# Third block: receptance, gate and query columns computed for the image rows alone

**Trace summary.** One profiled execution on the slowest core, in us unless ns is written; L12 is line 12 of the kernel. 1 busy time (PEld: TensorE's weight loads), 2 busy tenths in 40 slices (PEclk: granted clock), 3 DMA queues, 4 the chain that ended last, 5 costly groups with the idle time before them and its releaser, 6 DMA issues. The chain is left out here.

```text
span 2274.2 us, 35998 instructions
## 1 busy us (share of the span) xinstructions
PE 2064.7 (91%) x15718; PEld 1272.4 (56%) x15718; DVE 793.3 (35%) x1634; ACT 501.8 (22%) x1024; POOL 124.4 (5%) x126
## 2 busy tenths in 40 slices
PE   6989999999999999999998988899998998588886
PEld 3545568854445648874444867885578743322222
DVE  1474322211185323320235355436345502411112
ACT  2223321110113413210121332222331200111111
POOL 0000000000000000000000011000002100011111
PEclk9999999999999999999999878889998999799999
DMA  6351325534343235342301000101110045298995
GB/s 258 145 208 54 148 111 222 218 134 166 113 185 128 111 148 228 149 161 110 141 37 75 3 2 3 32 20 47 74 40 3 9 183 223 78 379 346 381 366 194
DMA packets 34237, 320.39 MB, mean 141 GB/s; under 512 B 6881, under 2 KB 9321, under 8 KB 13218
## 3 DMA queue, kind: packets, MB, share of 16 engines
q1 hardware_dynamic: 28610, 310.57, 34.9%
q0 software_dynamic: 5472, 7.52, 1.0%
HBM read 332.49 MB, written 14.77 MB: 153 GB/s over the span
## 5 line engine op out<-in xcount | busy, mean ns | idle before, releaser
L525 ACT ACTIVATE arena<-pair 128x512 f32<-128x512 f32 (+5 forms) x340 | 181.5, 547 | 707.3 <-PE pair L899 170.6
L1276 PE MATMUL pair<-arena,weight_ring 128*128 128x256 f32 x1408 | 310.5, 383 | 2.9 <-ACT arena L799 2.9
L899 PE MATMUL pair<-weight_ring,arena 128*128 128x512 f32 (+1 forms) x640 | 277.0, 586 | 19.2 <-issue 11.4
L1276 PEld LDWEIGHTS pair<-arena,weight_ring 128*128 128x128 f32 x1408 | 269.7, 192 | 43.8 <-issue 6.8
L899 PEld LDWEIGHTS pair<-weight_ring,arena 128*128 128x128 f32 x640 | 122.9, 195 | 155.7 <-issue 150.2
L1322 PE MATMUL pair<-weight_ring,arena 128*128 128x512 f32 x352 | 151.5, 592 | 3.1 <-DVE arena L1296 3.1
L1296 DVE SCALAR_TENSOR_TENSOR arena<-pair,columns,arena 128x255 f32<-128x255 f32 (+1 forms) x176 | 76.8, 478 | 201.8 <-ACT arena L1287 200.2
L2829 PE MATMUL pair<-arena 128*64 128x512 f32 x300 | 92.9, 686 | 25.8 <-DMA arena<-experts_in 16.1
L1322 PEld LDWEIGHTS pair<-weight_ring,arena 128*128 128x128 f32 x352 | 66.8, 190 | 86.7 <-issue 83.2
L1582 PEld LDWEIGHTS pair<-arena 64*64 64x64 f32 x3584 | 112.7, 141 | 3.8 <-issue 3.3
L1582 PE MATMUL pair<-arena 64*64 64x64 f32 x3584 | 114.6, 225 | 0.0
(11 more groups left out here) (505 smaller groups left out, 2641.9 us busy)
## 6 DMA issues: line engine op xcount, KB each, us to landing
weight_ring<-stream SPq DMA_DIRECT2D x85, 2048.0 KB, 7.3
arena<-experts_in SPq DMA_DIRECT2D x17, 2048.0 KB, 15.6
weight_ring<-experts_in SPq DMA_DIRECT2D x15, 2048.0 KB, 14.1
weight_ring<-experts_out SPq DMA_DIRECT2D x9, 2048.0 KB, 17.8
arena<-experts_out SPq DMA_DIRECT2D x7, 2048.0 KB, 19.7
weight_ring<-stream SPq DMA_DIRECT2D x4, 1024.0 KB, 4.9
arena<-rows_in SPq DMA_DIRECT2D x1, 3264.0 KB, 21.7
weight_ring<-stream SPq DMA_DIRECT2D x2, 1152.0 KB, 5.0
```

The lines of the kernel that those rows point to most:

```text
L525: copy_act = lambda dst, src: nc.scalar.activation(dst, src, ACT_F.Copy)
L899: last = mm(bank[b][:, 0:n], hT[:, k, m * P:(m + 1) * P], w[:, k * n:k * n + n], start=(j == 0), stop=(j == KD - 1))
L1276: last = mm(bank[b][:, j * S:(j + 1) * S], w[:, at:at + P], hT[:, k, :], start=(k == 0), stop=(k == KD - 1))
```

**Timings so far.**

| | us |
|---|---|
| median of 3 runs | 2281.31 (2279.49 to 2281.41) |
| profiled execution: span | 2274.2 |
| TensorE (PE) busy in the span | 2064.7 (91%) |
| VectorE (DVE) busy | 793.3 (35%) |
| ScalarE (ACT) busy | 501.8 (22%) |
| RWKV projections (L1396), first to last start of a product | 1085.7 to 1223.1 |
| conv projections (L1975), first to last start of a product | 1535.6 to 1660.6 |

**Computes.**

```python
def mixing_sublayer(u_lat, u_ctx, ...):
    a_lat, b_lat, gates_lat = split(u_lat @ w_in)
    a_ctx, b_ctx, gates_ctx = split(u_ctx @ w_in)
    oa_ctx, state_a = run_a(a_ctx, zeros_a)      # oa_ctx, ob_ctx are not read again
    ob_ctx, state_b = run_b(b_ctx, zeros_b)
    oa_lat, _ = run_a(a_lat, state_a)
    ob_lat, _ = run_b(to_col_major(b_lat, rows), state_b)
    return merge_branches(gates_lat, oa_lat, to_row_major(ob_lat, rows), ...)

# run_b, RWKV-7: r, k, v (512 columns each), w_lo, a_lo, g_lo (128 each), each after a token shift
#   cols = cols + (bidir_shift(cols) - cols) * mu
#   s   = s * w + (s a) b^T + v k^T      state: no r, no gate
#   y   = s r                            output: r; later times gate = sigmoid(g_lo) @ g2
# run_a, gated DeltaNet: q, k, v (512 each) = silu(depthwise_conv(qkv)), q and k l2-normed
#   s   = a (1 - b k k^T) s + b k v^T    state: no q
#   o   = s^T q                          output: q
```

**Modification.** Receptance (part 0) is projected and shifted for tiles 2 and 3 alone; of part 3 the context tiles make the first 256 columns of 384 (not the gate's 128). The first product in the rounds is therefore part 2 of tile 0. In the DeltaNet the four query tiles (0 to 3) are projected, copied, convolved, squared and summed for tokens 256 to 511 alone.

```diff
--- before.py
+++ after.py
@@ -1385,15 +1385,20 @@
             PARTS = {0: (0, 512), 1: (512, 512), 2: (1024, 512), 3: (1536, 384)}
             part_mark, x_turned = {}, []
 
+            def used_columns(s, seq):
+
+                return 2 * P if s == 3 and seq == 0 else PARTS[s][1]
+
             def project(T, s, w):
-                at, n = PARTS[s]
+                at, wide = PARTS[s]
+                n = used_columns(s, T // 2)
                 b = turn(4)
                 take(b)
 
                 def products():
                     for k in range(KD):
                         left = uT[:, k, T * P:(T + 1) * P] if T < 2 else uC[:, k, (T - 2) * P:(T - 1) * P]
-                        last = mm(bank[b][:, 0:n], left, w[:, k * n:k * n + n], start=(k == 0), stop=(k == KD - 1))
+                        last = mm(bank[b][:, 0:n], left, w[:, k * wide:k * wide + n], start=(k == 0), stop=(k == KD - 1))
                     return last
                 p = pe_after(products, *(ctx_turned if T < 2 else [m_uC]))
                 o, v = bc[:, T, at:at + n], bank[b][:, 0:n]
@@ -1402,9 +1407,10 @@
                 else:
                     part_mark[T, s] = out_dve(b, lambda: nc.vector.tensor_copy(o, v), p)
 
-            def shift(s):
-                at, n = PARTS[s]
-                for seq in range(2):
+            def shift(s, seqs=(0, 1)):
+                at = PARTS[s][0]
+                for seq in seqs:
+                    n = used_columns(s, seq)
                     both = []
                     for i in range(2):
                         b = turn(4)
@@ -1486,7 +1492,7 @@
 
             def squash():
                 nc.scalar.activation(bc[:, :, 1536:1664], bc[:, :, 1536:1664], ACT_F.Tanh)
-                return nc.scalar.activation(bc[:, :, 1792:1920], bc[:, :, 1792:1920], ACT_F.Sigmoid)
+                return nc.scalar.activation(bc[:, 2:4, 1792:1920], bc[:, 2:4, 1792:1920], ACT_F.Sigmoid)
             a_low = act_after(squash, shifted[3])
 
             def key_sums():
@@ -1499,7 +1505,7 @@
             a_keysums = act_after(lambda: nc.scalar.activation(rsk, rsk, ACT_F.Sqrt), m_keysums)
             m_rsk = dve_after(lambda: nc.vector.reciprocal(rsk, rsk), a_keysums)
             w0, w2 = open_slab(), open_slab(1)
-            project(0, 0, w0)
+            project(0, 2, w2)
             low_turned = []
             for T in range(T2):
                 b = 4 + T
@@ -1521,18 +1527,15 @@
             u_done = []
 
             def other_products():
-                project(1, 0, w0)
-                yield
-                for T in range(2):
-                    project(T, 2, w2)
-                    yield
+                project(1, 2, w2)
                 u_done.append(1)
+                yield
                 for T in (2, 3):
                     project(T, 0, w0)
                     if T == 3:
                         close_slab()
                     yield
-                yield from shift(0)
+                yield from shift(0, (1,))
                 for T in (2, 3):
                     project(T, 2, w2)
                     if T == 3:
@@ -1962,6 +1965,10 @@
             K_BACK = ((0, 0), (1, 0), (4, 0), (5, 0), (2, 1), (3, 1), (6, 2), (7, 2))
             finished, out_of, tapped, smoothed, summed = {}, {}, {}, {}, {}
 
+            def first_token(i):
+
+                return S if i < 4 else 0
+
             def project(j, w):
                 nonlocal zz_mark
                 i, b = CONV_ORDER[j], CONV_BANKS[j % 3]
@@ -1972,7 +1979,8 @@
                             PE.wait_ge(u_back[part], 32 if part == 0 else 16)
                         if i < 12:
                             at = ((j - 2 * (j > 9)) % 4 * KD + k) * P
-                            last = mm(bank[b][:, :], w[:, at:at + P], uT[:, k, :], start=(n == 0), stop=(n == KD - 1))
+                            last = mm(bank[b][:, first_token(i):T2 * P], w[:, at:at + P], uT[:, k, first_token(i):T2 * P],
+                                      start=(n == 0), stop=(n == KD - 1))
                         else:
                             m = i - 12
                             last = mm(bank[b][:, :], uT[:, k, S + m * P:S + m * P + P], w[:, 512 * k:512 * k + 512],
@@ -1980,8 +1988,9 @@
                     return last
                 p = pe_after(products, *(prepared_all if j < 2 else rwkv_end if j == 2 else [out_of[CONV_ORDER[j - 3]]]))
                 if i < 12:
-                    out_of[i] = act_after(lambda: copy_act(raw[:, i, :, 2:S + 2], bank[b][:, :].rearrange("p (a b) -> p a b", a=2)),
-                                          p, *rwkv_end)
+                    f = first_token(i) // S
+                    out_of[i] = act_after(lambda: copy_act(
+                        raw[:, i, f:2, 2:S + 2], bank[b][:, f * S:2 * S].rearrange("p (a b) -> p a b", b=S)), p, *rwkv_end)
                 else:
                     out_of[i] = act_after(lambda: nc.scalar.activation(zz[:, i - 12, :], bank[b][:, :], ACT_F.Silu), p)
                     z4 = zz[:, i - 12, :].rearrange("p (h n) -> p h n", h=4)
@@ -1990,27 +1999,29 @@
 
             def taps(i):
                 def fn():
-                    o = cv[:, i, :].rearrange("p (a b) -> p a b", a=2)
+                    f = first_token(i) // S
+                    o = cv[:, i, f * S:2 * S].rearrange("p (a b) -> p a b", b=S)
                     tap = lambda j: col("gconv", 1, 12 * j + i)
-                    link(nc.vector.tensor_scalar(o, raw[:, i, :, 0:S], tap(0), None, ALU.mult))
+                    link(nc.vector.tensor_scalar(o, raw[:, i, f:2, 0:S], tap(0), None, ALU.mult))
                     for j in range(1, 5):
-                        last = nc.vector.scalar_tensor_tensor(o, raw[:, i, :, j:S + j], tap(j), o, ALU.mult, ALU.add)
+                        last = nc.vector.scalar_tensor_tensor(o, raw[:, i, f:2, j:S + j], tap(j), o, ALU.mult, ALU.add)
                         if j < 4:
                             link(last)
                     return last
                 tapped[i] = dve_after(fn, out_of[i], pads)
 
                 def smooth():
-                    last = nc.scalar.activation(cv[:, i, :], cv[:, i, :], ACT_F.Silu)
+                    here = slice(first_token(i), T2 * P)
+                    last = nc.scalar.activation(cv[:, i, here], cv[:, i, here], ACT_F.Silu)
                     if i < 8:
                         link(last)
-                        last = nc.scalar.activation(squares[:, i, :], cv[:, i, :], ACT_F.Square)
+                        last = nc.scalar.activation(squares[:, i, here], cv[:, i, here], ACT_F.Square)
                     return last
                 smoothed[i] = act_after(smooth, tapped[i])
 
             def sums(i):
                 def fn():
-                    for T in range(T2):
+                    for T in range(first_token(i) // P, T2):
                         last = mm(bank[2 if i >= 4 else 1][:, 8 * T + i:8 * T + i + 1], squares[:, i, P * T:P * T + P], one_col,
                                   start=True, stop=True)
                     return last
@@ -2031,9 +2042,10 @@
                 taps(CONV_ORDER[-1])
 
             def inverse_root(at):
-                part = rs[:, :, at:at + 4]
+                first = first_token(at) // P
+                part = rs[:, first:T2, at:at + 4]
                 m = dve_after(lambda: nc.vector.tensor_scalar(
-                    part, bank[2 if at else 1][:, 0:8 * T2].rearrange("p (t n) -> p t n", n=8)[:, :, at:at + 4], EPS, None, ALU.add),
+                    part, bank[2 if at else 1][:, 8 * first:8 * T2].rearrange("p (t n) -> p t n", n=8)[:, :, at:at + 4], EPS, None, ALU.add),
                     summed[at + 3])
                 a = act_after(lambda: nc.scalar.activation(part, part, ACT_F.Sqrt), m)
                 yield
```

More of the change, by code:

```diff
@@ L1523, in other_products @@
             def other_products():
-                project(1, 0, w0)
+                project(1, 2, w2)
+                u_done.append(1)
                 yield
-                for T in range(2):
-                    project(T, 2, w2)
-                    yield
-                u_done.append(1)
                 for T in (2, 3):
```

**Forecast.** TensorE was taken to bound both changed stages: 36 us of its work removed, less 6 us lost to waits, gives 30 us off and 2251 us, range 2243 to 2262 us.

**After the run.** Run time went down by 1.2%.

The changed kernel takes 2250.81 us (median; 2250.41 to 2254.72 in 4 runs) against 2280.4 us (2275.7 to 2281.41 in 4 runs) before. The ratio is 0.9882 with a 95% interval of 0.9866 to 0.9898: 1.2% faster. By the medians the gain is 29.6 us; the interval of the ratio amounts to 23.3 to 30.6 us. The two traced executions have spans of 2274.2 and 2249.4 us, 24.8 us apart.

What follows compares the result with a forecast made beforehand.

Steps and rivals of the forecast that it cites:

- Before the recurrence, 22 us of products go: RWKV projections and shifts: receptance of the context tiles 14.1 us, its shift 3.5, gate columns 4.4, together 22 us off TensorE.
- The time goes with the columns: TensorE records: 0.44 us each at 512 columns, 0.22 at 256, so fewer columns take proportionally less time.
- The first query tile's 3.5 us only lengthen a wait: Convolutions: TensorE already waits 2.78 us in that round, so making this tile 3.5 us shorter only lengthens the wait.
- About 2.5 us of other new waits: Other short convolution rounds and the receptance shift within the preparation: about 2.5 us more of new TensorE waits.
- the forecast had 6: Both stages: 6 us of the 36 us of removed TensorE work were expected not to arrive.
- the 14.1 forecast for their products: Convolutions: the four query tiles are 64 records at half width, 14.1 us off TensorE.
- The way to the other side: Recurrence: idling drops TensorE's clock from 0.82 to 0.75, costing 27 us; with 10 us waits, 2288 us; slower: chance 0.02.

**Why the prediction was right.**

The forecast was 2251 us, 29 to 30 us less than before; measured are 2250.81 against 2280.4 us, ratio 0.9882 (0.9866 to 0.9898). The main cause is that TensorE is the limit in both stages, the RWKV projections and the convolutions, and lost products there: with TensorE's products alone put back, and the lighter work of the other engines kept, the kernel took 2276.87 us, 1.0008 (0.9992 to 1.0025) of the kernel before. With the RWKV half of the change alone it took 2260.97 us and with the convolution half alone 2267.06, both beside 2277.87 us before. The opposite case, only TensorE's products cut and the other engines' work kept, was not run.

Point by point:

- *Before the recurrence, 22 us of products go, and nearly all arrives.* The forecast took 0.44 us for a record of 512 columns and counted 80 records gone or shortened. The stretch from the first projection to the recurrence fell from 147.7 to 126.2 us, 21.5. New waits, which the forecast feared in the preparation of the recurrence, stayed small there: the wait at its end grew by 1.16 us (2.93 to 4.09).
- *The time goes with the columns.* So it came: a query tile of 16 records at half width takes 3.54 us from its start to the next instruction (1586.02 to 1589.56 in the trace of after), at full width 6.96 (1609.42 to 1616.38 before). The Trainium skill (TensorE: Matmul & The Clock Gate, section "Step-by-step: what each phase is for") says that one column of the streamed operand enters per cycle. The trace agrees that half the columns take half the time, but not on the rate: at 2.4 GHz one column per cycle would be an estimated 0.21 us for 512 columns, and a record of 512 float32 columns took 0.44 us, about two cycles a column.
- *The first query tile's 3.5 us only lengthen a wait, as TensorE already waited there for an earlier key tile.* So it came: 2.78 us became 6.18. When the sums of squares that stood in this wait were issued one round later, it was 1.86 us and the stage 109.4 us instead of 115.3.
- *About 2.5 us of other new waits.* The two stages together lost 4.9 us of their 36.1 (22.0 and 14.1) where the forecast had 6, so the sum was near; the kind was wrong. The convolutions gained 9.7 us of the 14.1 forecast for their products. Beside the longer wait, the second query tile ran at half clock and took 6.15 us instead of 3.5 (granted clock 0.50 from 1574.9 to 1580.0 us, the lower of its two levels, 1.2 instead of 2.4 GHz). Before, the tile there lost 1.8 us in this way (8.83 instead of 7.03). The longer wait (3.4 us) and the additional loss at the lower clock (some 0.8 us) make 4.2 of the 4.4 us that did not arrive. The Trainium skill (same page, section "HAM oscillation — how this bites in real kernels") tells of a kernel in which TensorE's waits send its clock down, so that the next tile starts slow; the trace agrees in the order of things. But a shorter wait alone did not help here: after 1.86 us the tile still ran at 0.54 and took 6.60 us.
- *The way to the other side, a lower clock in the recurrence, was left out of the sum and came in small.* The forecast's price for a clock of 0.75 instead of 0.82 there was 27 us. In the traced run of after the recurrence took 306.9 us instead of 302.2, at 0.82 instead of 0.85. With the RWKV half alone it took 303.5 and with the later sums 309.9; with TensorE's products put back it took 301.9 and with the convolution half alone 301.7. So the three kernels with long projections agree within 0.5 us and the three with short ones take 1.3 to 7.7 us more than before. At its start all three lose the same 1.57 us: behind a wait of 4.09 to 4.11 us instead of 2.92 to 2.93, the first products of the recurrence took 4.59 us instead of 3.02, at a clock of 0.63 instead of 1.00. The remainder is open: the code of these three is the same up to the end of the recurrence, and yet single traces of them differ by 6.4 us. No run takes the wait away, so it is not shown that the wait is the cause of the lower clock.

So the mechanism was right in the main: TensorE's products were the limit. That the total is right to a microsecond is in part luck. In the traces the two stages gained 31.2 us (21.5 and 9.7) where the forecast had 30, and the recurrence, for which it had no term, took 4.7 back: 26.5 us, between the 24.8 us of the spans and the 29.6 us of the medians, with an interval of the ratio that amounts to 23.3 to 30.6 us. The span traced before lies 6.2 us under the median of its kernel's runs, that of after 1.4 us. How wide single executions scatter is seen in the later batch: 20 of the kernel before took 2271.46 to 2289.84 us, the shortest at a mean clock of 0.949, the longest at 0.940.

**What to carry to other kernels.**

Where the stretch shows one engine full from end to end, work that nobody reads can be priced by its row's time per record; here 21.5 of 22 us arrived. Where the same engine already waits in a round, a shorter piece in front of the wait was worth nothing here, and is so until what it waits for comes earlier or what waits is issued later; here one round later brought the wait from 6.18 to 1.86 us. Put aside some microseconds for a lower clock behind new gaps (here 1.3 to 7.7 us), and build nothing on a difference of a few microseconds between single traces in a stage where the work is the same: the end of this kernel, behind the convolutions, took 609.1 to 615.1 us in six traces.

**What the runs showed of the hardware that was not expected.**

The same 6712 records of the recurrence kept TensorE busy for 256 us at a mean granted clock of 0.85 in the three traces with long projections before them, and for 257.8, 261.2 and 264.5 us at 0.82 to 0.84 in the three with short ones. In these three the program is the same up to the end of the recurrence, so one program can differ there by several microseconds from trace to trace.

The clock was at its lower level, 0.50, behind a wait of 6.18 us, and with the sums of squares issued later also behind a wait of only 1.86 us, where the tile ran at 0.54. In both, small products stood between the wait and the slow tile, eight 4x4 records among them.
